# Last feed-forward finished with tokens on partitions, last weight block in two transfers, small inputs joined and issued from ScalarE

## The chip, the cores and the metric

The kernel runs on the 8 cores of one Trainium2 chip, each core on its own part of the sequence, without any exchange between the cores. The metric is the device time of the slowest core in microseconds. Engines are named as in the profile: PE (TensorE), DVE (VectorE), ACT (ScalarE), SP (SyncE, which here only issues transfers), and the 16 DMA engines of a core.

## The reference, cut to what matters

Two layers; each is a SwiGLU feed-forward, a mixer of four branches, and a second SwiGLU feed-forward. Sequence 512, width 1024, D_FF 2816, all float32:

```python
for l in range(DEPTH):
    mod = (silu(c) @ ada_w[l] + ada_b[l]).reshape(b, 9, 1, D_MODEL)     # shifts, scales, gates
    h = modulate(rmsnorm(x, ffn1_norm[l]), sh1, sc1)
    x = x + 0.5 * g1 * swiglu(h, ffn1_wi[l], ffn1_wo[l])
    h = modulate(rmsnorm(x, mix_norm[l]), sh2, sc2)
    x = x + g2 * hybrid_mixer(h, ...)
    h = modulate(rmsnorm(x, ffn2_norm[l]), sh3, sc3)
    x = x + 0.5 * g3 * swiglu(h, ffn2_wi[l], ffn2_wo[l])                # (silu(gate) * up) @ wo
```

The change touches the loading of the inputs and the last line of the last layer.

## The kernel before, in words

Each core computes 64 tokens of the output (CHUNK) and carries 128 tokens of halo ahead of them (T = 192), since attention, pooling and convolutions look back. So every core reads all weights of both layers once, as one stream.

The weight stream consists of 215 blocks of 1 MB (BLOCK = 16 tiles of 128x128 float32; in SBUF 8 KB for each of the 128 partitions), and of 72 blocks of 1 MB with the conditioning matrix (ada_w), which DVE multiplies with cond and sums. Both kinds go into the same 13 slots (ring, ada_buf). SP issues all of them in the order of PLAN: before each it waits until the slot's last content was used (blocks_used, counted by PE, or mod_cols, counted by DVE), lines 530 to 539. A block's arrival is counted on slot_loaded of its slot. Ahead of the stream SP issues, one after another, c, mats, positions, freq, ada_bias, x and par (lines 523 to 528); after the stream's block 31 it issues valid, key_mask and per_window (line 542).

At the start PE spreads c over the partitions (line 971), ACT takes its silu, and DVE works out the rotary angles from positions and freq (lines 1684 to 1695) before its first conditioning block. A feed-forward ahead of the last one keeps channels on partitions or is computed in split halves (hi and lo parts of float32, w_hi and ring_lo). From the tail of the last layer on only 64 tokens are left. There the activations are the stationary operand, and the weights move: halves() gives for each 128-row slice two matmuls of 64 columns stationary and 512 moving (fewer in the narrow rounds), with the two halves of the output's 1024 columns on partitions 0 to 63 and 64 to 127 of one PSUM bank. Products so have tokens on partitions; for the residual stream x, which has channels on partitions, they are turned back.

tail_ffn(), the last feed-forward, works in four rounds (ROUNDS): gate matmuls, up matmuls, silu on ACT, product on DVE, and a turn of the product to channels on partitions (turn_act on PE, line 944, copied by ACT, line 1122). Then the output product follows (bank "y", 22 slices, 11 blocks). After the last of it ACT copies the bank to y_out (line 1093), PE turns it in four 128x128 transposes (turn_y, line 613), DVE scales and adds it to x in eight steps (update, line 1346), and SP stores x in three pieces of 4, 3 and 1 channel groups (line 546), each as soon as its steps are done. PSUM banks are handed out in the fixed order of the list uses; claim() makes PE wait until the use eight entries earlier was released.

Of the kernel before, what the change touches and what calls it, by code (L numbers as in the profile page):

```python
# [33 lines left out]
CORES = 8  # L34
# [72 lines left out]
assert BLOCKS * BLOCK == LAYERS * LAYER_TILES  # L107

# [124 lines left out]
def trunk_program(nc, io):  # L233
    ctx = ExitStack()
    with ctx:
# [21 lines left out]
        ada_bias = sb("ada_bias", [P, ADA_STEPS])  # L257
        par = sb("par", [P, LAYERS, NPAR])
        freq = sb("freq", [P, 1])
        valid = sb("valid", [P, T])  # L260
        key_mask = sb("key_mask", [P, 2, P])
        per_window = sb("per_window", [P, len(WINDOWS), N])
# [23 lines left out]
        tail_act = [sb(f"tail_act{i}", [P, 512]) for i in range(2)]  # L286
        place[0] = region
# [42 lines left out]
        def sig(name, per_layer=1):  # L330
# [3 lines left out]
        cond_loaded, small_loaded, x_loaded, par_loaded, masks_loaded, out_stored = (  # L334
            sig(n) for n in ("cond_loaded", "small_loaded", "x_loaded", "par_loaded", "masks_loaded", "out_stored"))
# [20 lines left out]
        tail_ffn_done, act_turned = sig("tail_ffn_done"), sig("act_turned")  # L356

# [19 lines left out]
        tail_silu, act_copied = sig("tail_silu"), sig("act_copied")  # L377

# [26 lines left out]
        tail_gated, tail_added, tail_act_ready = sig("tail_gated"), sig("tail_added"), sig("tail_act_ready")  # L405

# [97 lines left out]
        use((l, "y", 1), y_copied, 0, 1)  # L504
        use((l, "act_turn", len(ROUNDS) - 1), act_copied, 0, len(ROUNDS) - 1)
        use((l, "y_turn", 1), x_updated, l, 3 * DK - 1)
# [14 lines left out]
        @block.sync  # L521
        def _(sp):
            sp.dma_start(cond[0:1, :], io["c"]).then_inc(cond_loaded.sem, 16)
            sp.dma_start(mats[:], io["mats"]).then_inc(cond_loaded.sem, 16)
            for dst, src in ((angle_i, "positions"), (freq, "freq"), (ada_bias, "ada_bias")):
                sp.dma_start(dst[:], io[src]).then_inc(small_loaded.sem, 16)
            sp.dma_start(x[:], io["x"]).then_inc(x_loaded.sem, 16)
            sp.dma_start(par[:], io["par"]).then_inc(par_loaded.sem, 16)
            for kind, i, slot, before in PLAN:
                if before is not None:  # L530
                    was, n = before
                    if was == "ada":
                        sp.wait_ge(mod_cols.sem, ADA_BLOCK * (n + 1))
                    else:
                        sp.wait_ge(blocks_used.sem, n + 1)
                if kind == "ada":
                    sp.dma_start(ada_buf[slot][:], io["ada"][i]).then_inc(slot_loaded[slot].sem, 16)  # L537
                else:
                    sp.dma_start(ring[slot][:], io["stream"][i]).then_inc(slot_loaded[slot].sem, 16)
                    if i == MASKS_AFTER:  # L540
                        for dst, src in ((valid, "valid"), (key_mask, "key_mask"), (per_window, "per_window")):
                            sp.dma_start(dst[:], io[src]).then_inc(masks_loaded.sem, 16)
            pieces = ((0, 4), (4, 7), (7, 8))
            for a, b in pieces:
                sp.wait_ge(x_updated.sem, x_updated(LAYERS - 1, 2 * DK + b - 1))
                sp.dma_start(io["out"][:, a:b, :], x[:, a:b, T - CHUNK:]).then_inc(out_stored.sem, 16)
            sp.wait_ge(out_stored.sem, 16 * len(pieces))

        @block.tensor
        def _(pe):  # L550
# [37 lines left out]
            def halves(out, tokens, width, start, stop, done=None):  # L588


                for j in range(2):
                    b, i = divmod(tile[0], BLOCK)
                    if i == 0:
                        slot, nth = SLOT_OF["weights", b]
                        pe.wait_ge(slot_loaded[slot].sem, 16 * nth)
# [341 lines left out]
            def tail_ffn(l):  # L937
# [8 lines left out]

                for r, (_, width) in enumerate(ROUNDS):
                    for side in ("tail_gate", "tail_up"):
# [6 lines left out]
                        if r and side == "tail_gate":  # L955
                            turn_act(r - 1)
                out = claim((l, "y", 1))
# [8 lines left out]
                turn_y((l, "y_turn", 1), 1)  # L966
# [21 lines left out]
        def _(act):  # L988
# [127 lines left out]
            def tail_ffn(l):  # L1116
# [9 lines left out]
                for r, (_, width) in enumerate(ROUNDS):  # L1126
# [5 lines left out]
                    if r:  # L1132
                        copy_act(r - 1)
                copy_act(len(ROUNDS) - 1)
                copy_y(l, 1)
# [95 lines left out]

            act.wait_ge(cond_spread.sem, 2)
# [8 lines left out]
            act.wait_ge(par_loaded.sem, 16)  # L1241
# [12 lines left out]
        def _(dve):  # L1254
# [179 lines left out]

            def tail_ffn(l):
# [6 lines left out]
                update(l, 2)  # L1442

            def mixer(l):
# [3 lines left out]
                if l == 0:  # L1448
                    dve.wait_ge(masks_loaded.sem, 48)
# [232 lines left out]
            dve.wait_ge(small_loaded.sem, 48)  # L1682
# [15 lines left out]
            dve.wait_ge(par_loaded.sem, 16)  # L1698
# [18 lines left out]
def _lay_out(inputs):  # L1717
# [35 lines left out]
    for l in range(LAYERS):  # L1753
# [70 lines left out]
        "ada_bias": f["ada_b"].reshape(-1, P).T,  # L1824
        "c": f["c"].reshape(1, D),
        "freq": np.tile((10000.0 ** (-np.arange(0, HD, 2, dtype=np.float32) / HD)).astype(np.float32), 4)[:, None],
        "par": np.stack(par, axis=1),
# [8 lines left out]
    for c in range(CORES):  # L1836
# [7 lines left out]
            "valid": np.broadcast_to(real.astype(np.float32), (P, T)),  # L1844
            "key_mask": np.broadcast_to(np.where(keys, 0.0, -1e30).astype(np.float32), (P, 2, P)),
            "per_window": np.broadcast_to((1.0 / np.stack(seen)).astype(np.float32), (P, len(WINDOWS), N)),
# [19 lines left out]
```

## Time and profile before

| what | value |
|---|---|
| time, median of 2 runs | 929.47 us (929.03 to 929.91) |
| profiled execution, its time | 929.25 us |
| profiled execution, span of its slowest core (core 6) | 927.5 us |
| spans of all cores | 921.5 to 927.5 us |
| read from memory by one core | 302.88 MB |
| mean rate over the span | 327 GB/s |

The span runs from the first to the last instruction of a core; the profiled execution's own time is 1.75 us more than the span of its slowest core. Rows below are of core 6 unless their group says another. Shares of the DMA are the mean of 16 engines.

### The profile page before, as it was taken

To read this page: it belongs to the slowest core of one execution; us is meant where nothing else is said; L and a number is where in the kernel's file an instruction comes from. 1 tells how busy PE (TensorE), PEld (TensorE's weight loads), DVE (VectorE), ACT (ScalarE), POOL (GpSimd) and SP (SyncE) were. 2 spreads that over 40 slices of the span, in tenths; PEclk is the share of its full clock that TensorE was granted. 3 is DMA by queue.
4 is the path that set the end of the run, shared out by engine and by line. 5 is a ranking of instruction groups with operands and counts; after the bars stand their busy time and mean duration, and the time that the engine had idled before them with its cause. 6 is when DMAs were issued, how large, how long until landed. Compare 5 with 4: busy or idle time off the path is not lost.

```text
span 927.5 us, 11454 instructions; the slowest of 8 cores (921.5 to 927.5 us)
## 1 busy us (share of the span) xinstructions
PE 768.7 (83%) x4575; PEld 627.6 (68%) x4575; DVE 536.0 (58%) x1119; ACT 263.5 (28%) x432; POOL 0.2 (0%) x4
## 2 busy tenths in 40 slices
PE   3198997999799869989799987999899955776765
PEld 2197887899799869989687765887699611231231
DVE  5744543443579976543799868989679853110000
ACT  2100100000111034211686757877511130030000
POOL 0000000000000000000000000000000000000000
PEclk9599999999999989999799999999999988879999
DMA  8999999999999999999999999999998999999994
GB/s 261 341 334 338 336 338 335 336 337 334 335 333 336 327 338 338 337 329 328 334 336 342 330 340 331 341 335 330 342 341 287 316 339 340 342 336 326 342 331 156
DMA packets 43750, 303.88 MB, mean 328 GB/s; under 512 B 5937, under 2 KB 6577, under 8 KB 6962
## 3 DMA queue, kind: packets, MB, share of 16 engines
q1 hardware_dynamic: 43698, 303.16, 97.3%
q8 instruction: 36, 0.59, 0.3%
q14 instruction: 16, 0.13, 0.0%
HBM read 302.88 MB, written 0.26 MB: 327 GB/s over the span
## 4 chain that ended last, share of the span: by engine, by line
DMA 51%; PE 31%; DVE 11%; ACT 3%; SPq 2%; issue 2%; DVEq 0%; ACTq 0%
DMA ring<-stream_in 48%; PE bank L579 15%; PE bank L682 5%; PE bank L683 4%; PE bank L684 4%; DMA ada_buf<-ada_in 3%; DVE ada_buf L1272 3%; DVE conv_out L1472 2%; DVE odd_taps L1472 2%; SPq L537 1%; DVE ring_lo L1317 1%; ACT w_hi L1006 1%; PE bank L622 1%; PE bank L597 1%; ACT square L996 0%
## 5 line engine op out<-in xcount | busy, mean ns | idle before, releaser
L579 PE MATMUL bank<-h,ring 128*128 128x128 f32 (+2 forms) x2176 | 311.3, 304 | 49.2 <-ACT h L1024 29.9
L579 PEld LDWEIGHTS bank<-h,ring 128*128 128x128 f32 x2176 | 302.6, 197 | 59.5 <-ACT h L1024 27.1
L1272 DVE SCALAR_TENSOR_TENSOR ada_buf<-ada_buf,cond 128x1024 f32<-128x1024 f32 x144 | 171.7, 1219 | 9.6 <-DMA ada_buf<-ada_in 9.4
L1317 DVE TENSOR_TENSOR ring_lo<-ring,w_hi 128x1024 fp32r<-128x1024 f32 x132 | 155.1, 1222 | 20.7 <-ACT w_hi L1006 18.8
L1006 ACT ACTIVATE w_hi<-ring 128x1024 fp32r<-128x1024 f32 x132 | 135.1, 1058 | 57.9 <-DMA ring<-stream_in 30.1
L597 PE MATMUL bank<-ring,h 128*64 128x512 f32 (+2 forms) x384 | 79.1, 553 | 34.5 <-DMA ring<-stream_in 32.6
L682 PE MATMUL bank<-w_hi,h_hi 128*128 128x512 f32 x192 | 74.3, 387 | 13.2 <-DVE ring_lo L1317 6.7
L597 PEld LDWEIGHTS bank<-ring,h 128*64 128x64 f32 x384 | 26.8, 146 | 83.8 <-issue 42.4
L684 PE MATMUL bank<-ring_lo,h_hi 128*128 128x512 f32 x192 | 73.3, 382 | 0.0
L683 PE MATMUL bank<-w_hi,h_lo 128*128 128x512 f32 x192 | 73.1, 381 | 0.0
L1346 DVE SCALAR_TENSOR_TENSOR x<-bank,mod_gate,x 128x128 f32<-128x128 f32 (+2 forms) x48 | 13.7, 335 | 94.5 <-PE bank L579 48.4
L579 PE MATMUL bank<-first_act,ring 128*128 128x192 f32 x352 | 58.5, 327 | 3.9 <-DMA ring<-stream_in 3.9
L579 PEld LDWEIGHTS bank<-first_act,ring 128*128 128x128 f32 x352 | 57.1, 190 | 5.3 <-DMA ring<-stream_in 4.0
L1366 DVE TENSOR_TENSOR first_act<-silu,bank 128x192 f32<-128x192 f32 x22 | 7.8, 355 | 78.5 <-ACT silu L1047 78.5
L682 PEld LDWEIGHTS bank<-w_hi,h_hi 128*128 128x128 f32 x192 | 37.1, 193 | 23.2 <-issue 9.3
L1047 ACT ACTIVATE silu<-bank 128x192 f32<-128x192 f32 x22 | 7.3, 331 | 128.5 <-PE bank L579 128.5
L683 PEld LDWEIGHTS bank<-w_hi,h_lo 128*128 128x128 f32 x192 | 37.2, 194 | 6.6
L684 PEld LDWEIGHTS bank<-ring_lo,h_hi 128*128 128x128 f32 x192 | 37.0, 193 | 6.9
L682 PE MATMUL bank<-w_hi,act_hi 128*128 128x512 f32 x88 | 35.6, 405 | 3.9 <-DVE ring_lo L1317 3.9
L1472 DVE SCALAR_TENSOR_TENSOR conv_out<-z,par,conv_out 128x128 f32<-128x128 f32 (+1 forms) x120 | 37.7, 314 | 0.0
L1440 DVE TENSOR_TENSOR tail_act<-tail_act,bank 128x512 f32<-128x512 f32 (+2 forms) x4 | 2.1, 521 | 61.1 <-PE bank L597 61.1
L1472 DVE SCALAR_TENSOR_TENSOR odd_taps<-z,par,odd_taps 128x128 f32<-128x128 f32 (+1 forms) x112 | 35.2, 314 | 0.0
(179 smaller groups left out, 649.6 us busy)
## 6 DMA issues: line engine op xcount, KB each, us to landing
ring<-stream_in SPq DMA_DIRECT2D x215, 1024.0 KB, 28.1
ada_buf<-ada_in SPq DMA_DIRECT2D x72, 1024.0 KB, 26.6
x<-x_in SPq DMA_DIRECT2D x1, 768.0 KB, 6.8
mats<-mats_in SPq DMA_DIRECT2D x1, 256.0 KB
per_window<-per_window_in SPq DMA_DIRECT2D x1, 256.0 KB, 26.2
par<-par_in SPq DMA_DIRECT2D x1, 218.0 KB, 7.5
key_mask<-key_mask_in SPq DMA_DIRECT2D x1, 128.0 KB, 26.6
out_x<-x SPq DMA_DIRECT2D x1, 128.0 KB, 2.0
```

The source lines that it names most:

```text
L537: sp.dma_start(ada_buf[slot][:], io["ada"][i]).then_inc(slot_loaded[slot].sem, 16)
L579: mm = nc.tensor.matmul(out, ring[slot_at(b)][:, i, :], rhs, start=start, stop=stop)
L597: mm = nc.tensor.matmul(out[CHUNK * j:CHUNK * j + CHUNK, :], tokens, ring[slot_at(b)][:, i:i + width, :].rearrange("p i m -> p (i m)"), st ...
L622: mm = nc.tensor.matmul(out, ones, square[:, m, t0:], start=m == 0, stop=m == DK - 1)
L682: release(nc.tensor.matmul(result, a1, w1, start=first, stop=False))
L683: release(nc.tensor.matmul(result, a2, w1, start=False, stop=False))
L684: return nc.tensor.matmul(result, a1, w2, start=False, stop=last)
L1006: S.activation(w_hi[g % HI_BUFS][:], ring[slot_at(b)][:, i:i + HALF_BLOCK, :], ACT.Copy).then_inc(hi_done.sem, 1)
L1272: V.scalar_tensor_tensor(w, w, 1.0, cond[:], ALU.mult, ALU.mult, accum_out=mods[:, i:i + 1]).then_inc(mod_cols.sem, 1)
L1317: V.tensor_tensor(ring_lo[slot_at(b)][:, i:i + HALF_BLOCK, :], ring[slot_at(b)][:, i:i + HALF_BLOCK, :], w_hi[g % HI_BUFS][:].bitcast(F32) ...
L1346: V.scalar_tensor_tensor(x[:, m, t0:], y, mod_gate[:, g, m:m + 1], x[:, m, t0:], ALU.mult, ALU.add).then_inc(x_updated.sem, 1)
L1472: ins = V.scalar_tensor_tensor(sums[t % 2], src, w, sums[t % 2], ALU.mult, ALU.add)
```

## The change: what it does

1. At the start SP issues only mats ahead of the stream. ACT issues c, x, positions, and one joined transfer "small" (ada_bias, par of both layers and freq in one tensor, 581 numbers for each partition). The three masks become one transfer of 960 numbers for each partition, at the same place of SP's order.
2. The last weight block is issued as two transfers of 8 tiles each, 4 KB for each partition; PE waits for the second (end_loaded) ahead of its first tile.
3. In tail_ffn() PE forms, after round 1, x with tokens on partitions (x_tok, 8 matmuls against the identity) and a row of the gates 0.5 * g3 for every token (gate_row, 2 matmuls of ones against diagonals that DVE builds in end_gate() after round 0). ACT copies both to SBUF in round 2.
4. After the output product DVE multiplies the bank with gate_row and adds x_tok, each in two halves of 256 columns, and SP stores each half when it is added. The copy of y, its turn on PE, and the eight steps of update() are gone. The output tensor has tokens on partitions, and the host only reshapes it.

```diff
@@ sync engine, start and end
-            sp.dma_start(cond[0:1, :], io["c"]).then_inc(cond_loaded.sem, 16)
             sp.dma_start(mats[:], io["mats"]).then_inc(cond_loaded.sem, 16)
-            for dst, src in ((angle_i, "positions"), (freq, "freq"), (ada_bias, "ada_bias")):
-                sp.dma_start(dst[:], io[src]).then_inc(small_loaded.sem, 16)
-            sp.dma_start(x[:], io["x"]).then_inc(x_loaded.sem, 16)
-            sp.dma_start(par[:], io["par"]).then_inc(par_loaded.sem, 16)
             for kind, i, slot, before in PLAN:
...
                 if kind == "ada":
                     sp.dma_start(ada_buf[slot][:], io["ada"][i]).then_inc(slot_loaded[slot].sem, 16)
+                elif i == BLOCKS - 1:
+                    sp.dma_start(ring[slot][:, 0:BLOCK - DK, :],
+                                 io["stream"][i][:, 0:BLOCK - DK, :]).then_inc(slot_loaded[slot].sem, 16)
+                    sp.dma_start(ring[slot][:, BLOCK - DK:, :], io["stream"][i][:, BLOCK - DK:, :]).then_inc(
+                        end_loaded.sem, 16)
                 else:
                     sp.dma_start(ring[slot][:], io["stream"][i]).then_inc(slot_loaded[slot].sem, 16)
                     if i == MASKS_AFTER:
-                        for dst, src in ((valid, "valid"), (key_mask, "key_mask"), (per_window, "per_window")):
-                            sp.dma_start(dst[:], io[src]).then_inc(masks_loaded.sem, 16)
-            pieces = ((0, 4), (4, 7), (7, 8))
-            for a, b in pieces:
-                sp.wait_ge(x_updated.sem, x_updated(LAYERS - 1, 2 * DK + b - 1))
-                sp.dma_start(io["out"][:, a:b, :], x[:, a:b, T - CHUNK:]).then_inc(out_stored.sem, 16)
-            sp.wait_ge(out_stored.sem, 16 * len(pieces))
+                        sp.dma_start(masks[:], io["masks"]).then_inc(masks_loaded.sem, 16)
+            for c in range(2):
+                cols = slice(256 * c, 256 * c + 256)
+                sp.wait_ge(end_added.sem, c + 1)
+                sp.dma_start(io["out"][:, cols], end_x[:, cols]).then_inc(out_stored.sem, 16)
+            sp.wait_ge(out_stored.sem, 32)
@@ TensorE, halves()
+                    if tile[0] == END_TILE:
+                        pe.wait_ge(end_loaded.sem, 16)
@@ TensorE, tail_ffn()
+                def by_token():
+                    out = claim((l, "x_tok"))
+                    pe.wait_ge(x_updated.sem, x_updated(l, 2 * DK - 1))
+                    for i in range(4):
+                        for j in range(2):
+                            mm = nc.tensor.matmul(out[CHUNK * j:CHUNK * j + CHUNK, i * P:i * P + P],
+                                                  x[:, 4 * j + i, OUT[l]:], ident, start=True, stop=True)
+                    mm.then_inc(x_tok_done.sem, 1)
+                    out = claim((l, "gate_row"))
+                    for j in range(2):
+                        pe.wait_ge(end_diag_ready.sem, j + 1)
+                        mm = nc.tensor.matmul(out[CHUNK * j:CHUNK * j + CHUNK, :], ones[:, 0:CHUNK], end_diag[j][:],
+                                              start=True, stop=True)
+                    mm.then_inc(gate_row_done.sem, 1)
...
                         if r and side == "tail_gate":
                             turn_act(r - 1)
+                    if r == 1:
+                        by_token()
...
-                turn_y((l, "y_turn", 1), 1)
@@ ScalarE, tail_ffn()
+                    if r == 2:
+                        act.wait_ge(x_tok_done.sem, 1)
+                        S.activation(x_tok[:], bank_of[l, "x_tok"][:], ACT.Copy).then_inc(x_tok_copied.sem, 1)
+                        act.wait_ge(gate_row_done.sem, 1)
+                        S.activation(gate_row[:], bank_of[l, "gate_row"][:], ACT.Copy).then_inc(gate_row_copied.sem, 1)
                 copy_act(len(ROUNDS) - 1)
-                copy_y(l, 1)
@@ ScalarE, start
+            act.dma_start(cond[0:1, :], io["c"]).then_inc(cond_loaded.sem, 16)
+            act.dma_start(x[:], io["x"]).then_inc(x_loaded.sem, 16)
+            act.dma_start(angle_i[:], io["positions"]).then_inc(positions_loaded.sem, 16)
+            act.dma_start(small[:], io["small"]).then_inc(small_loaded.sem, 16)
             act.wait_ge(cond_spread.sem, 2)
@@ VectorE, tail_ffn()
+            def end_gate(l):
+                g, c = 3 * l + 2, (l * MODS + 8) * DK
+                dve.wait_ge(mods_done.sem, l * MODS + 9)
+                V.tensor_scalar(mod_gate[:, g, :], mods[:, c:c + DK], 0.5, None, ALU.mult).then_inc(gate_coef.sem, 1)
+                dve.wait_ge(gate_coef.sem, gate_coef(l, 2))
+                for j in range(2):
+                    V.tensor_tensor(end_diag[j][:].rearrange("p (i f) -> p i f", i=4),
+                                    ident.unsqueeze(1).broadcast_to((P, 4, P)),
+                                    mod_gate[:, g, 4 * j:4 * j + 4].unsqueeze(2).broadcast_to((P, 4, P)),
+                                    ALU.mult).then_inc(end_diag_ready.sem, 1)
...
+                    if r == 0:
+                        end_gate(l)
-                update(l, 2)
+                dve.wait_ge(gate_row_copied.sem, 1)
+                dve.wait_ge(y_done.sem, y_done(0, 1))
+                halves = [slice(256 * c, 256 * c + 256) for c in range(2)]
+                for cols in halves:
+                    V.tensor_tensor(end_y[:, cols], bank_of[l, "y", 1][:, cols], gate_row[:, cols],
+                                    ALU.mult).then_inc(end_scaled.sem, 1)
+                dve.wait_ge(x_tok_copied.sem, 1)
+                for c, cols in enumerate(halves):
+                    dve.wait_ge(end_scaled.sem, c + 1)
+                    V.tensor_tensor(end_x[:, cols], end_y[:, cols], x_tok[:, cols], ALU.add).then_inc(end_added.sem, 1)
@@ VectorE, start
-            dve.wait_ge(small_loaded.sem, 48)
+            dve.wait_ge(positions_loaded.sem, 16)
+            dve.wait_ge(small_loaded.sem, 16)
```

## Rows read from the trace of the kernel before

**Rows 1.** The page: busy time, the span in 40 slices, shares of the chain.

```profile
PE 768.7 (83%) x4575; PEld 627.6 (68%) x4575; DVE 536.0 (58%) x1119; ACT 263.5 (28%) x432; POOL 0.2 (0%) x4
...
DMA  8999999999999999999999999999998999999994
GB/s 261 341 334 338 336 338 335 336 337 334 335 333 336 327 338 338 337 329 328 334 336 342 330 340 331 341 335 330 342 341 287 316 339 340 342 336 326 342 331 156
...
DMA 51%; PE 31%; DVE 11%; ACT 3%; SPq 2%; issue 2%; DVEq 0%; ACTq 0%
```

**Rows 2.** Windows, core 6: length, busy us (count) by engine, PE clock, DMA share, GB/s.

```profile
700.00:720.00 20.00, 20.00 (x176) 19.52 (x175) 19.18 (x57) 1.84 (x3) 0.00 (x0) 1.00 0.78 267
760.00:850.00 90.00, 60.66 (x240) 20.31 (x240) 17.68 (x42) 9.82 (x25) 0.00 (x0) 0.85 1.00 337
```

**Rows 3.** Timeline of SP and ACT, the start.

```profile
0.73 1.28 ACT L1234 ACT_TABLE_LOAD   x1 [0.73 <-PEq L1857]
0.74 0.34 SPq L523 DMA_DIRECT2D cond<-c_in  x1
1.14 0.37 SPq L524 DMA_DIRECT2D mats<-mats_in  x1
...
3.91 6.36 SPq L537 DMA_DIRECT2D ada_buf<-ada_in  x9
```

**Rows 4.** Windows of the start, core 6.

```profile
3.00:9.00 6.00, 3.78 (x4) 1.17 (x4) 1.42 (x5) 1.09 (x2) 0.00 (x0) 1.00 0.91 205
...
16.00:26.00 10.00, 0.00 (x0) 0.00 (x0) 7.75 (x13) 1.52 (x2) 0.00 (x0) 0.67 0.99 333
```

**Rows 5.** Timeline of DVE, the start.

```profile
7.44 0.26 DVE L1684 CAST k_sq<-angle_i 128x192 f32<-128x192 int32 x1 [6.58 <-DMA ada_bias<-ada_bias_in]
...
14.42 1.23 DVE L1272 SCALAR_TENSOR_TENSOR ada_buf<-ada_buf,cond 128x1024 f32<-128x1024 f32 x1 [1.85 <-DMA ada_buf<-ada_in]
```

**Rows 6.** Timeline of the end, all engines.

```profile
917.56 1.94 PE L597 MATMUL bank<-ring,act_in 128*64 128x512 f32 x8 [0.49 <-DMA ring<-stream_in]
...
920.09 1.94 PE L597 MATMUL bank<-ring,act_in 128*64 128x512 f32 x8 [0.59 <-DMA ring<-stream_in]
...
922.07 0.60 ACT L1093 ACTIVATE y_out<-bank 128x512 f32<-128x512 f32 x1 [26.80 <-PE bank L597]
...
922.72 0.66 PE L613 MATMUL bank<-mats,y_out 128*128 128x128 f32 x4 [0.69 <-ACT y_out L1093]
923.48 1.63 DVE L1346 SCALAR_TENSOR_TENSOR x<-bank,mod_gate,x 128x64 f32<-128x64 f32 x8 [33.52 <-PE bank L613]
924.37 1.51 SPq L546 DMA_DIRECT2D out_x<-x  x3
```

**Rows 7.** Windows of the last microseconds of the stream, core 6.

```profile
916.00:920.00 4.00, 3.01 (x14) 0.66 (x10) 0.00 (x0) 0.00 (x0) 0.00 (x0) 1.00 0.05 23
```

**Rows 8.** Timeline of PE on core 4, the last group of the output product.

```profile
914.09 1.94 PE L597 MATMUL bank<-ring,act_in 128*64 128x512 f32 x8 [0.60 <-DMA ring<-stream_in]
```

**Rows 9.** DVE instructions of the shapes that the change adds.

```profile
749.21 0.69 DVE L1599 TENSOR_TENSOR probs<-probs,soft 128x512 f32<-128x512 f32 x1
749.82 0.28 DVE L1617 TENSOR_TENSOR window<-u 128x127 f32<-128x127 f32 x1
...
883.07 0.42 DVE L1440 TENSOR_TENSOR tail_act<-tail_act,bank 128x256 f32<-128x256 f32 x1 [10.22 <-PE bank L597]
```

**Rows 10.** Issues of the stores: KB, us to landing.

```profile
out_x<-x SPq DMA_DIRECT2D x1, 128.0 KB, 2.0
...
out_x<-x SPq DMA_DIRECT2D x1, 32.0 KB, 1.7
```

**Rows 11.** Matmuls of the rows formed earlier: ns min/median/max.

```profile
L654 PE MATMUL bank<-diag,mats x20: 592/618/643, 72.9 to 126.5; 128*64 128x512 f32 x20
```

**Rows 12.** What PE waited for, 868 to 920 us: us in total, times, longest.

```profile
PE bank L597 <- DMA ring<-stream_in: 16.8, 16, 2.0
```

## What I predict, and how it is worked out

> **What bounds the kernel now.** I read the page first. No engine is the bound as a whole: PE is busy 83% of the span, and the strip of the DMA shows nine tenths or more in every slice but the first and the last, at 326 to 342 GB/s except for two slices near 700 us [rows 1]. The chain gives 51% to DMA, 31% to PE and 11% to DVE [rows 1]. So the stream sets the pace, and a change in its total duration is worth its full size only if the stream starts earlier, idles less, carries fewer bytes, or has less behind its last byte. Then the windows: between 700 and 720 us PE is busy all the time and the stream falls to 267 GB/s at a share of 0.78, because the 13 slots are full; from 760 us on the share is 1.00 again at 337 GB/s [rows 2]. Up to that dip both stream and compute hang on deliveries, so what the stream gains at the start is carried through. Bytes are the same after the change. There are therefore two places: the first 10 us and the last 10.
>
> **Start.** SP issues cond at 0.74, mats at 1.14, and the first conditioning block at 3.91 [rows 3]. With only mats ahead of it the first block is issued at about 0.74 + 0.37 + 0.04 = 1.15, which is 2.76 us earlier. That is the upper bound of what the start can give. What is moved goes to ACT: four issues, by the rows of SP about 0.43 + 0.04 each, 1.8 us in all. ACT has a table load of 1.28 us there at 0.73 [rows 3]; whichever of the two comes first, x, c, positions and small are issued by 3.8 us. Behind ACT's issues are queued the silu of cond and the squares of x, neither needed before the first conditioning product at 14.42 or the first weights long after it. DVE's angle work starts at 7.44, and its first conditioning product at 14.42 [rows 5], 1.85 us after it was free; so positions and small may land up to 1.8 us later at no cost, and beyond that DVE catches up, since a block costs it two instructions of 1.2 us and the stream needs 3.1 us (1.05 MB at 333 GB/s) to bring the next.
>
> Does an earlier issue make an earlier stream? From 3 to 9 us the engines are busy at a share of 0.91 but move only 205 GB/s, against 333 later [rows 4]. That is (333 - 205) x 6 / 333 = 2.3 us of stream lost while small rows are carried (4 bytes for freq, 0.5 to 2 KB for the others, by the shapes). If large rows fill in beside them, nearly all of the 2.3 comes back; if the engines' time is the small rows' own, only freq's 128 rows of 4 bytes and one further set of short rows go away, near nothing. I take 1.5 us, above the middle, because the same rows are now issued beside 8 KB rows and not ahead of them, and because two of six sets vanish. Bounds 0 and 2.76.
>
> The Trainium skill, "DMA: Bandwidth & Descriptors", section "Issuing engines are not separate DMA queues", says that transfers started by different engines end up on the same 16 DMA engines and interleave there, and that issuing from more than one saves only the sequencer's time. By that rule the start is worth nothing wherever the 16 are already at work, as the share of 0.91 suggests; that is my first rival.
>
> **Masks.** Three transfers become one of 960 numbers a partition, the same bytes. The ninth to eleventh slice of the strip, where they are issued and land, run at 337, 334 and 335 GB/s like their neighbours [rows 1], so nothing is to be seen; I take 0.1 us, bounds 0 and 0.3 (1% of a 23 us slice). DVE's wait for them is long satisfied.
>
> **Last block.** PE starts on it at 920.09 and takes 1.94 us for eight records; its group before started at 917.56, and PE was idle only 0.59 us between [rows 6]. In the last 4 us the DMA share is 0.05 at 23 GB/s [rows 7]: one engine of the 16 (1/16 = 0.06) is still carrying its part, and a block needs of it 65.5 KB / 23 to 26 GB/s = 2.5 to 2.8 us, which is the 2.53 us between the two groups. So the first half of the block lands about 1.27 us ahead of the second. PE is by then still in the group before, until 919.50. It can begin at 919.50 and end at 919.50 + 1.94 = 921.44 plus about 0.1 for the wait between the halves, against 922.03. The gain is thus not half a group (0.97) but the idle time, 0.59, less 0.1: I take 0.5. Core 4, the fastest, has the same 0.60 ahead of its last group [rows 8]. Bounds: +0.6; downwards, if 4 KB rows run on that engine as poorly as the mixed rows at the start (205 for 333), the last 2.5 us become 4.1, and the sum is 0.6 - 1.6 = -1.0.
>
> **What follows the last matmul.** Before: 922.03, copy on ACT 0.60 from 922.07, turn on PE 0.66 from 922.72, eight updates 1.63 from 923.48, to 925.11; issues from 924.37 to 925.88 [rows 6], of which the third begins near 925.4, since SP is still on the second; it lands 1.7 later [rows 10], 927.1, and the span ends at 927.5. That is 5.5 us after the last matmul. After: DVE starts 0.04 after it. A product of 128x256 with a PSUM operand is 0.42 [rows 9], and one instruction follows another of 128x512 after 0.61 where its duration is 0.69 [rows 9], so 0.08 overlaps and the four follow at 0.34: products at +0.04 and +0.38, sums at +0.72 and +1.06, ends at +1.14 and +1.48. SP issues at +1.17, is busy 0.41, issues again at about +1.6, and 128 KB take 2.0 to land [rows 10]: +3.6, and with the same 0.4 behind it +4.0. Gain 5.5 - 4.0 = 1.5; I take 1.4, since each added wait may cost some hundredths. Bounds: 0.9 (if the sums don't overlap with the products at all and the second store is held up 0.3) and 1.9 (stores in long rows landing in 1.7).
>
> **Work added, costed at nothing.** PE: x_tok is eight matmuls of 128 columns, two times the four turns of 0.66 [rows 6], 1.3 us; gate_row is four records at 592 to 643 ns whose pitch is a good quarter us [rows 11], 1.1 us. These 2.4 us stand before round 2 at about 872. From 868 to 920 PE waits 16.8 us for the stream in 16 waits, of up to 2.0 [rows 12], so it has caught up after three or four blocks, long before the end. Without that cover the cost is 2.4 us. Behind by_token on PE stand the matmuls of round 2, and behind those the release of slots; the blocks still to be issued find others in flight. ACT: two copies of 0.60 [rows 6] in round 2, placed behind copy_act, when both banks have long been written; behind them stands the silu of round 3. DVE: two products of 128x512, 0.69 each [rows 9], and a small one after round 0, with the product of round 1 next, a round later. Waits for x_updated, mods_done, gate_row_copied and x_tok_copied are satisfied tens of microseconds ahead.
>
> **The sum.** 1.5 + 0.1 + 0.5 + 1.4 = 3.5 us. The profiled execution took 929.25 (span 927.5 and 1.75 around it), 0.2 below the median of the two runs shown, so 929.25 - 3.5 = 925.75; I say 925.8.
>
> **Rivals.** (a) The start gives nothing: the share of 0.91 between 3 and 9 us speaks for it, the 205 GB/s against it. Then 929.25 - 2.0 = 927.2. It is also what the skill's rule would make of the edit.
> (b) The start gives all: the stream begins 2.76 us earlier and loses nothing to small rows. For it speaks the full rate from 16 us on [rows 4]; against, that x's and small's rows still have to be carried. Then 925.8 - 1.3 = 924.5, or 924.0 if the stores in long rows are quicker too.
> (c) Slower than before: the stream reaches the dip earlier, but compute between the split feed-forward and 720 us, which is PE's (20.00 us busy of 20.00 [rows 2]), doesn't come earlier in step, or the slowest core meets a lower clock in it. On core 6 the dip already costs (337 - 267) x 20 / 337 = 4.2 us [rows 2]. If it grows once more by that much, the result is 925.75 + 4.2 = 929.9; it decides from 3.5 us on. Against it: both are driven by the same deliveries before, and a stream that comes earlier by 1.5 can lose only these 1.5 there, if nothing else changes.
> (d) The split of the last block does harm (-1.0): 927.3. It falls together with (a) in its time.
>
> **How the numbers follow.** Forecast with its bounds (924.9 to 926.6): 0.50. (a) or (d): 0.28. (b): 0.12. (c): 0.10. All of them together reach from 923.7 (2.76 + 0.3 + 0.6 + 1.9 = 5.6) to about 930. A range of 8 in 10 leaves out most of (c) and the outer part of (b): 923.3 to 928.4, with half a microsecond for the scatter between executions (929.03 to 929.91 before). A measurement of this kernel can tell a change from none at about 2%, 18.6 us; every case is far inside. Faster by over 2%: 0.01; within: 0.98; slower by over 2%: 0.01.
>
> **What would show it.** SP's first block issued near 1.15; GB/s between 3 and 9 us well above 205 (near 280 for 1.5 us, unchanged for (a)); the first conditioning product ahead of 14.42. The last two groups of four records without idle time but for 0.1; about 4.0 us from the last matmul to the end of the span; the third to last thing on the chain a DVE sum and not a turn. In the middle: the dip near 700 us of the slowest core no deeper than 267 GB/s. The prediction is wrong if the stream's last byte comes less than 1 us earlier though it started earlier, which would put the cause into the dip (c) or the lone engine's backlog at the end, which fills the last 4 us on core 6 [rows 7] and whose length I can't derive.

## The result, and the profile after

The changed kernel took 924.82 us in the median (44 runs), the kernel before 928.33 us (42 runs) beside it. The ratio is 0.9958 with a 95% interval of [0.9945, 0.9971]: 3.9 us less by this ratio, between 2.7 and 5.1 (the medians lie 3.5 us apart). The forecast was 925.8 from 929.25, 3.5 us less.

The parts are each worth about what such a ratio can resolve, so below they are read from the traces, and, for times, from the span of every core in every execution. For the second, I take the pairs of cores (0 and 1, 2 and 3, ...) whose mean granted clock stayed at 0.938 or more, and the mean of their spans with two standard errors, since in other pairs the clock was lower and the span longer by more than any part of this change is worth (in one execution 930.6 and 928.8 us at 0.92, where the other cores took 918.8 to 923.5 at 0.94 to 0.95). They are called undisturbed below. Any cut between 0.935 and 0.943 gives the same differences within 0.1 us.

The page of the profile after, its slowest core (core 4). Busy time by engine, then the strip and the head of the chain:

```profile
span 922.7 us, 11483 instructions; the slowest of 8 cores (919.1 to 922.7 us)
...
PE 766.6 (83%) x4591; PEld 625.4 (68%) x4591; DVE 536.6 (58%) x1117; ACT 264.1 (29%) x433; POOL 0.2 (0%) x4
...
GB/s 273 335 335 333 336 338 338 335 337 339 331 336 338 339 334 339 337 333 328 336 340 336 332 339 342 334 332 329 342 343 308 285 338 343 338 327 336 340 340 200
...
DMA 44%; PE 36%; DVE 14%; ACT 4%; issue 2%; SPq 0%; ACTq 0%; DVEq 0%
```

The first slice moves 273 GB/s against 261 [rows 1]; the rest of the strip is the same within its scatter, the two slices of the dip included (308 and 285 against 287 and 316). The windows of the start and of the dip say it more closely:

```profile
3.00:9.00 6.00, 3.78 (x4) 1.16 (x4) 0.00 (x0) 2.02 (x3) 0.00 (x0) 1.00 0.99 253
...
700.00:720.00 20.00, 20.00 (x171) 19.13 (x170) 18.22 (x53) 1.05 (x2) 0.00 (x0) 1.00 0.84 280
```

253 GB/s where there were 205 [rows 4]; 280 in the dip where there were 267 [rows 2]. These are the slowest core of each profile, which is not the same core. In the mean of the eight cores it is 238 against 196 GB/s between 3 and 9 us, and 310 against 312 in the dip, no difference. A core has on average 10.58 MB at 36 us after the start, against 10.25 (windows up to 36 us, GB/s times length): 0.33 MB more, which at 334 GB/s are 1.0 us.

The timeline of the start, all issues:

```profile
0.73 0.53 ACTq L1265 DMA_DIRECT2D cond<-c_in  x1
0.74 0.38 SPq L534 DMA_DIRECT2D mats<-mats_in  x1
...
1.17 4.99 SPq L543 DMA_DIRECT2D ada_buf<-ada_in  x9
1.30 0.36 ACTq L1266 DMA_DIRECT2D x<-x_in  x1
1.69 0.45 ACTq L1267 DMA_DIRECT2D angle_i<-positions_in  x1
2.17 0.45 ACTq L1268 DMA_DIRECT2D small<-small_in  x1
2.65 1.28 ACT L1271 ACT_TABLE_LOAD   x1 [2.65 <-issue]
```

The stream's first block is issued at 1.17 and not at 3.91 [rows 3], as worked out; ACT issues first and loads its table afterwards. But what ACT issued comes late. The issues with their KB and the time to landing, then DVE's first instructions:

```profile
x<-x_in ACTq DMA_DIRECT2D x1, 768.0 KB, 10.4
...
small<-small_in ACTq DMA_DIRECT2D x1, 290.5 KB, 18.0
```

```profile
20.28 0.26 DVE L1745 CAST k_sq<-angle_i 128x192 f32<-128x192 int32 x1 [19.42 <-DMA small<-small_in]
...
25.33 1.22 DVE L1309 SCALAR_TENSOR_TENSOR ada_buf<-ada_buf,cond 128x1024 f32<-128x1024 f32 x1
```

small needs 18.0 us to land; DVE begins its angles at 20.28 instead of 7.44 and its conditioning products at 25.33 instead of 14.42 [rows 5]. In the mean of the cores the first weight product comes at 47.2 us against 43.3.

The end, PE and what follows it:

```profile
912.63 1.94 PE L609 MATMUL bank<-ring,act_in 128*64 128x512 f32 x8 [0.91 <-DMA ring<-stream_in]
...
915.05 3.65 PE L609 MATMUL bank<-ring,act_in 128*64 128x512 f32 x16 [0.49 <-DMA ring<-stream_in]
...
918.83 0.76 DVE L1497 TENSOR_TENSOR end_y<-bank,gate_row 128x256 f32<-128x256 f32 x2 [32.56 <-PE bank L609]
919.50 0.75 DVE L1502 TENSOR_TENSOR end_x<-end_y,x_tok 128x256 f32<-128x256 f32 x2
919.94 0.82 SPq L556 DMA_DIRECT2D out_x<-end_x  x2
```

The last two groups of eight records are one group of 16 in 3.65 us, without the 0.59 us of idle time between them [rows 6]. The last matmul ends at 918.70 and the span at 922.7: 4.0 us, where there were 5.5. In the mean of the eight cores it is 3.94 against 5.45.

### The profile page after: what moved, and what is told of

It is laid out like the page before. It is cut to its first block, busy times and chain, and to the rows that moved or that the text cites. A ratio compares the mean times of both kernels' runs of the same rounds, so it can differ in the third digit from the quotient of the medians.

```text
span 922.7 us, 11483 instructions; the slowest of 8 cores (919.1 to 922.7 us)
## 1 busy us (share of the span) xinstructions
PE 766.6 (83%) x4591; PEld 625.4 (68%) x4591; DVE 536.6 (58%) x1117; ACT 264.1 (29%) x433; POOL 0.2 (0%) x4
## 4 chain that ended last, share of the span: by engine, by line
DMA 44%; PE 36%; DVE 14%; ACT 4%; issue 2%; SPq 0%; ACTq 0%; DVEq 0%
DMA ring<-stream_in 42%; PE bank L589 21%; DVE ada_buf L1309 5%; PE bank L694 4%; PE bank L695 4%; PE bank L696 4%; DMA small<-small_in 2%; DVE conv_out L1532 2%; DVE ring_lo L1354 2%; DVE odd_taps L1532 2%; ACT w_hi L1035 1%; PE bank L609 1%; ACT square L1025 1%; DVE rms L1320 0%; ACT L1042 0%
## 5 line engine op out<-in xcount | busy, mean ns | idle before, releaser
L1532 DVE SCALAR_TENSOR_TENSOR conv_out<-z,small,conv_out 128x128 f32<-128x128 f32 (+1 forms) x120 | 37.5, 313 | 0.0
L1204 ACT ACTIVATE gate_sig<-bank,small 128x128 f32<-128x128 f32 x32 | 11.5, 367 | 82.3 <-PE bank L589 82.3
## 6 DMA issues: line engine op xcount, KB each, us to landing
x<-x_in ACTq DMA_DIRECT2D x1, 768.0 KB, 10.4
```

The costliest lines, as they stand in the source:

```text
L1204: S.activation(gate_sig[i % 2][:], bank_of[l, BRANCHES[b], m][:, 0:N], ACT.Sigmoid, bias=par_col(l, "b_gate", which * DK + m)).then_inc(si ...
L1532: ins = V.scalar_tensor_tensor(sums[t % 2], src, w, sums[t % 2], ALU.mult, ALU.add)
```

## The experiments

**First, the parts one by one, and a changed order of ACT's issues.** Start alone:

```diff
 # kernel before, with
+            act: c, x, positions, small          (SP keeps mats, then the stream)
-            sp: c, positions, freq, ada_bias, x, par
```

> The kernel before with the start's part alone: mats alone on SP, then the stream; c, x, positions and the joined small issued by ACT. Masks, last block and end as before. My forecast for this part was 1.5 us. Theory A (the stream gains only what fills the engines beside the small rows): 36 us after the start a core has 0.3 MB more than before (before: 10.25 MB, mean of the eight cores), the last matmul group ends 0.7 to 1.2 us earlier in the mean of the cores, time 0.7 to 1.2 us less. Theory B (the late landing of small, 18 us after its issue in the changed kernel, delays the first weights' use by 4 us and deepens the dip near 715 us): the time is the same as before or more, with the bytes at 36 us up all the same.

Split alone:

```diff
 # kernel before, with
+                elif i == BLOCKS - 1:   # two transfers of 8 tiles, the second on end_loaded
```

> The kernel before with its last weight block in two transfers and nothing else. Forecast for this part: 0.5 us. If one lone DMA engine brings the last blocks at 2.53 us each, the two groups of the last blocks run without idle time between them but some 0.1 us, and the gain is the 0.60 us of idle time ahead of the last group. If the shorter rows cost that engine, the last half lands later and the idle time ahead of it is 0.5 us or more: no gain, up to 1.0 us loss.

The end on tokens alone, with the joined masks:

```diff
 # changed kernel, with
-            act.dma_start(...)  x4, small joined
+            sp.dma_start(...)  x7, as before
-                elif i == BLOCKS - 1:
```

> The kernel before with the end on tokens (x_tok, gate_row, products and sums in halves, two stores) and the joined masks; start and last block as before. Forecast: from the end of the last matmul to the end of the span 4.0 us against 5.45, so 1.4 to 1.5 us less; idle time ahead of the last group 0.60 as before. A rival would be that the 2.1 us which PE spends on the two extra products reach the end: then the gain is near zero or a loss of 0.6 us.

Another order of issues:

```diff
 # changed kernel, ACT's issues
-  c, x, positions, small
+  c, small, positions, x
```

> The changed kernel with ACT's issues in the order c, small, positions, x (before: c, x, positions, small). Theory A: small lands some 5 us earlier, DVE's first conditioning product comes at about 20 us and not at 25.4, the first weight product 3 to 4 us earlier than 47.2, and the time is that of the changed kernel within 0.3 us, since the stream is never short of free slots before 700 us. Theory B (late compute costs): 0.5 to 2 us less than the changed kernel, with a shallower dip between 710 and 720 us (mean of the cores in the changed kernel: 290 GB/s).

Measured. The ratios to the kernel before all include 1: 1.0014 [0.9967, 1.006], 0.9989 [0.9951, 1.0027], 0.9987 [0.9956, 1.0017] and 0.9991 [0.9955, 1.0027]. The slowest core's time doesn't tell such parts apart. The mean spans of the undisturbed pairs and the traces do (each trace number is the mean of eight cores):

| kernel | mean span | against before | MB at 36 us | last matmul to end | first weight product |
|---|---|---|---|---|---|
| before, same chip | 923.70 +- 0.37 | | 10.25 (first profile) | 5.45 | 43.3 |
| start alone | 922.51 +- 0.59 | -1.2 +- 0.7 | 10.63 | 5.45 | 47.2 |
| split alone | 922.47 +- 0.63 | -1.2 +- 0.7 | 10.27 | 5.47 | 43.0 |
| end on tokens alone | 921.68 +- 0.62 | -2.0 +- 0.7 | 10.24 | 3.86 | 43.2 |
| changed, small ahead of x | 919.49 +- 0.69 | -4.2 +- 0.8 | 10.61 | 3.87 | 42.1 |

In the traces each part shows only in its own column. The spans of the three parts alone add up to 4.4 +- 1.5, of which the masks, joined in the third, are a share that was not tried alone. The split's trace shows the closed gap; PE on core 7 of that kernel (with the turn of y still behind the last matmul):

```profile
914.97 1.94 PE L606 MATMUL bank<-ring,act_in 128*64 128x512 f32 x8 [1.86 <-DMA ring<-stream_in]
917.37 3.65 PE L606 MATMUL bank<-ring,act_in 128*64 128x512 f32 x16 [0.47 <-DMA ring<-stream_in]
921.72 0.66 PE L622 MATMUL bank<-mats,y_out 128*128 128x128 f32 x4 [0.70 <-ACT y_out L1102]
```

The start alone gives its gain in spite of first weight products 4 us later, so theory B of that run (lateness eats all of the gain) is not borne out by the spans. small ahead of x landed in 9.2 us instead of 17.5 to 18.5, and brought the weight product back by 5 us; what that is worth is asked below, beside the changed kernel itself.

Whether the earlier bytes are still ahead behind the dip, these profiles do not show. Between 710 and 720 us a core moved, in the mean of the eight, 256 GB/s with the start alone and 273 with small ahead of x, but 313 with the split alone and 316 with the end alone, all four on this chip. So the dip was deeper where the stream had started early, by 50 GB/s, which over 10 us are 0.5 MB, more than the lead at 36 us. Windows added up to 760 us give 252.0 and 252.4 MB for the two early starts and 252.1 and 251.9 for the other two; the cores of one execution differ so much that each of these means is open by 0.3 to 1.1 MB. The last matmul of the start alone ended 0.5 us earlier than in the profile before, where 0.7 to 1.2 were expected. For the start's gain in time there are thus only the spans.

**Second, the queue, and the engine that seemed to lag.**

The yardstick is the changed kernel unaltered:

> The changed kernel itself, beside the next three on the same chip, so that they have a yardstick: mean span of its undisturbed cores 3.5 us below that of the kernel before.

```diff
 # changed kernel, with
-            act.dma_start(angle_i ...); act.dma_start(small ...)
+            sp.dma_start(angle_i ...); sp.dma_start(small ...)     (behind mats, ahead of the stream)
```

> The changed kernel with positions and small issued by SP between mats and the stream (c and x stay on ACT); the stream's first block is issued 0.9 us later than in the changed kernel. Theory A (only the issue queue decides when small lands: behind the stream's blocks of the other queue it waits its turn, ahead of them it doesn't): small lands within 6 us, DVE starts its angles near 6 us and its conditioning products at the first block's landing, 11 to 14 us, first weight product at 40 to 42 us; bytes at 36 us as in the changed kernel less 0.1 MB. Time: equal to the changed kernel within 0.5 us if an early compute is worth nothing, 0.7 to 1.5 us less if it keeps slots free near 715 us.

```diff
 # changed kernel, weight blocks BLOCKS-4 to BLOCKS-1
+                        for p, q in ((0, 120), (120, 128)):
+                            sp.dma_start(ring[slot][p:q, a:b, :], io["stream"][i][p:q, a:b, :])
```

> The changed kernel, with each of the last four weight blocks split by partitions as well: 120 partitions in one transfer and 8 in another, all counted on semaphores of their own. Theory A: the engine that alone brings the last blocks at 2.53 us each is the one that takes the last 8 partitions of 128, and a transfer over 120 partitions leaves it out; then the stretch at the end with a DMA share of 0.06 shrinks from about 5 us to under 2, and the time is 3 to 5 us less than the changed kernel. Theory B: the lone engine is another one, or the lag is spread over several: the stretch stays or grows by up to 1 us, and the time is the same or up to 1 us more.

```diff
 # kernel before, SP's issues ahead of the stream
-  c, mats, positions, freq, ada_bias, x, par
+  c, mats, positions, small, x
```

> The kernel before with freq, ada_bias and par joined to small, but all inputs still issued by SP ahead of the stream (c, mats, positions, small, x): two issues fewer, the stream's first block 0.94 us earlier. It separates the joining from the second queue. If the gain of the start comes from fewer rows and issues, bytes at 36 us are 0.2 to 0.35 MB above the kernel before and the span 0.7 to 1.2 us less, as with the start's part alone; if it comes from the second queue filling the engines, 0.1 MB and 0.3 us at most.

| kernel | ratio to before | mean span | against before | MB at 36 us | first weight product |
|---|---|---|---|---|---|
| before, same chip | | 909.60 +- 0.23 | | | |
| changed | 0.9967 [0.9934, 1.0001] | 906.23 +- 0.37 | -3.4 +- 0.4 | 10.95 | 46.8 |
| small on SP | 0.9971 [0.9937, 1.0005] | 905.96 +- 0.33 | -3.6 +- 0.4 | 10.88 | 40.8 |
| partitions 120 and 8 | 1.0042 [1.001, 1.0074] | 912.57 +- 0.41 | +3.0 +- 0.5 | 10.96 | 46.9 |
| joined, all on SP | 0.9997 [0.9953, 1.004] | 909.37 +- 0.35 | -0.2 +- 0.4 | 10.80 | 41.3 |

This chip was 1.5% quicker as a whole (909.60 against 923.70). The changed kernel's gain is -3.4 +- 0.4 here. Bringing the first weight product forward by 6.0 us is worth 0.3 +- 0.5 us, nothing that can be seen. (small itself landed 8.1 us after its issue on SP, not within the 6 that were expected.)

Joining alone brings the stream's first block forward to 2.94 us and is worth 0.2 +- 0.4 us. The changed kernel is 3.1 +- 0.5 us below it. Of these the end behind the last matmul accounts for 1.6 (5.44 to 3.88) and the closed gap for 0.6, which leaves, as an estimate, 1.0 +- 0.5 us for the second queue; by bytes at 36 us it is less, 0.15 MB or 0.45 us. In the same way the changed kernel's 3.4 +- 0.4 leaves 1.2 +- 0.4 for the whole start, the same as the start alone on the other chip. So the spans point to the move to ACT as the larger share of the start's gain, and the bytes do not settle it: no profile of the kernel before was taken on this chip.

The partition split did the opposite of what theory A expects. Windows of its slowest core, ahead of those blocks and in them:

```profile
880.00:886.00 6.00, 3.93 (x18) 1.05 (x16) 0.00 (x0) 0.00 (x0) 0.00 (x0) 1.00 1.00 343
890.00:902.00 12.00, 6.12 (x20) 1.64 (x22) 0.00 (x0) 0.00 (x0) 0.00 (x0) 0.86 0.94 214
```

The DMA share stays at 0.94, but the rate falls from 343 to 214 GB/s: 4.2 MB of such blocks would take 19.6 us instead of 12.2. The engines are nearly as busy and move less; on all eight cores it is 209 to 239 GB/s in this window. This costs 6.3 +- 0.6 us against the changed kernel. A part of it is PE's own on some cores: it waited longer for each block, its clock fell (0.86 in the window above), and on cores 0 and 4 the last 16 records took 5.35 us instead of 3.65.

```profile
904.66 5.35 PE L614 MATMUL bank<-ring,act_in 128*64 128x512 f32 x16 [2.78 <-DMA ring<-stream_in]
```

Theory A had little to win here in any case. On this chip the unaltered changed kernel hardly has the stretch in which one engine works alone. First a window of the changed kernel's first profile (core 4), in the last 4 us before its last matmul ends:

```profile
914.80:916.80 2.00, 1.75 (x8) 0.63 (x10) 0.00 (x0) 0.00 (x0) 0.00 (x0) 1.00 0.07 29
```

Then, on this chip, the windows of its slowest core at the same distance from the last matmul's end (903.87) and right behind:

```profile
900.00:902.00 2.00, 1.78 (x10) 0.65 (x12) 0.00 (x0) 0.00 (x0) 0.00 (x0) 1.00 0.73 297
902.00:904.00 2.00, 1.88 (x10) 0.41 (x6) 0.01 (x1) 0.00 (x0) 0.00 (x0) 1.00 0.01 4
```

A share of 0.73 stands where the same kernel had 0.07 in its first profile, and the kernel before 0.05 [rows 7]. So the lone engine's backlog seems to belong to the chip or the execution and not to the kernel, and which engine lagged stays open. The split of the last block doesn't hang on it: in the changed kernel the last 16 records are one group on all eight cores here too, and in the kernel with the inputs joined on SP, whose last block is whole, the idle time ahead of the last group is 0.58 to 0.77.

**Third, the idle time of the split, the cover of the added products, and a candidate.**

```diff
 # changed kernel, with
+   positions and small on SP; the last three blocks each in two transfers; second store issued by ACT
```

> A candidate to beat both: the changed kernel with positions and small issued by SP ahead of the stream, the last three weight blocks each in two transfers of 8 tiles (in the changed kernel only the last), and the second store issued by ACT. Working: with one block split PE ends 1.35 us after the last half's landing, with the block before split as well 0.97 us after it, so 0.3 to 0.4 us; the second store issued 0.1 us earlier; small's place 0 to 0.3 us. Together 0.4 to 0.8 us less than the changed kernel; if more and smaller transfers cost the stream, up to 0.5 us more than it.

```diff
 # changed kernel, with
-                elif i == BLOCKS - 1:   # and the wait on end_loaded
```

> The changed kernel with its last block in one transfer again. The two last groups of eight records come apart again by 0.6 us of idle time, and the mean span of undisturbed cores is 0.5 to 0.6 us above the changed kernel's on the same chip; no difference would say that the idle time was not the split's to win.

```diff
 # changed kernel, TensorE
-                    if r == 1:
-                        by_token()
                 for kk in range(FK): ...          # output product
+                by_token()                        # and ACT's two copies behind copy_act
```

> The changed kernel with x_tok and gate_row formed behind the last matmul of the output product and not after round 1, ACT's two copies behind them. If they are free where the change puts them because PE waits for the stream there, they cost their full length here: 2.1 us on PE, of which DVE's first product needs all, and 0.6 to 1.2 us of copies: the end behind the output product's last matmul grows from 3.9 to 6.5 to 7 us, the time by 2.6 to 3.2 us.

> The start's part alone once more, on the chip of the three others. If its first run was right (1.2 us less by the mean span of undisturbed cores, 0.38 MB more at 36 us), it is again 0.8 to 1.5 us below the kernel before; with the joining alone worth 0.2 us, the rest is the second queue's.

Measured. On this third chip the mean granted clock was below 0.93 on nearly all cores in all four kernels, and the times decide nothing: ratios to the kernel before of 1.004 [0.9984, 1.0097], 1.0016 [0.9942, 1.0089], 1.0015 [0.9955, 1.0076] and 1.0043 [0.998, 1.0107]. What remains are the traces of the stretches, in which the clock was full.

Without the split (core 0), the gap is back, 0.60 us:

```profile
912.83 1.94 PE L601 MATMUL bank<-ring,act_in 128*64 128x512 f32 x8 [0.48 <-DMA ring<-stream_in]
915.36 1.94 PE L601 MATMUL bank<-ring,act_in 128*64 128x512 f32 x8 [0.60 <-DMA ring<-stream_in]
```

Without the cover (core 0), the two products stand in the path:

```profile
915.92 1.05 PE L964 MATMUL bank<-mats,x 128*64 128x128 f32 x16
916.80 1.04 PE L970 MATMUL bank<-end_diag,mats 128*64 128x512 f32 x4
917.01 0.60 ACT L1163 ACTIVATE x_tok<-bank 128x512 f32<-128x512 f32 x1 [28.90 <-PE bank L964]
917.87 0.60 ACT L1165 ACTIVATE gate_row<-bank 128x512 f32<-128x512 f32 x1 [0.26 <-PE bank L970]
918.50 0.75 DVE L1494 TENSOR_TENSOR end_y<-bank,gate_row 128x256 f32<-128x256 f32 x2 [36.02 <-ACT gate_row L1165]
```

From the output product's last matmul to the end it is now 6.17 us in the mean of the cores, against 3.85 in the kernel without the split, which has the cover: 2.3 us, somewhat less than the 2.6 to 3.2 that I had expected, since the copy of x_tok runs beside the second product. So the place after round 1 saves 2.3 us behind the last matmul. That it does so in the kernel's time as well could not be measured on this chip.

With three blocks split (core 0), PE waits for the last half by itself and ends one half behind its landing:

```profile
907.60 3.46 PE L609 MATMUL bank<-ring,act_in 128*64 128x512 f32 x12 [0.40 <-DMA ring<-stream_in]
911.33 2.24 PE L609 MATMUL bank<-ring,act_in 128*64 128x512 f32 x8 [0.27 <-DMA ring<-stream_in]
...
914.80 0.35 SPq L556 DMA_DIRECT2D out_x<-end_x  x1
915.14 0.34 ACTq L1170 DMA_DIRECT2D out_x<-end_x  x1
```

The last eight records take 2.24 us with 0.3 of waiting inside, so PE has no finished half left to work off when the last one lands, as intended. The second store is issued 0.34 us after the first, where the two on SP stand 0.4 apart in the changed kernel (0.82 us for both), and the end behind the last matmul is 3.81 us against 3.85. Whether the 0.4 to 0.8 us that I had expected arrive in the time was not measurable here. The start alone once more has 10.97 MB at 36 us, the same as the changed kernel without the split beside it (10.96): it delivers the same early bytes as there, and its time was not measurable.

## Why the prediction was right, point by point

- **The time.** 924.82 lies 1.0 below the forecast of 925.8. Nearly all of that is the base: I started from one execution at 929.25, and the kernel before took 928.33 in the median of 42. The change itself was forecast at 3.5 and came out between 3.4 and 3.9. That the total fits so well is in part luck, as the largest term was too large by 0.3 to 0.5 us and two of the others were too small by 0.1 each, all inside what the measurement leaves open.
- **The bound.** Right, as far as shown. The gains of the three parts, read singly in the traces, 1.0 (0.33 MB), 0.6 (the idle time) and 1.5 (5.45 to 3.94), make 3.1, and the spans give 3.4 +- 0.4, the ratio 3.9 with 1.2 to either side. That a lead of the start is carried through the dip was argued and not shown: the spans agree with it, the bytes behind the dip don't tell.
- **Start, the sum.** Taken at 1.5, measured at 1.0 by bytes and 1.2 +- 0.7 by spans: too large by about a third, inside its bounds. The rate between 3 and 9 us rose to 253 on the slowest core (238 in the mean), not to the 280 that 1.5 us would need. The working had "small rows" of at most 2 KB in this window and left out x, whose rows are 6 KB (768 KB over 128 partitions) and are the larger part of the 1.2 MB moved in it; x has to be carried as before. Rival (a), no gain, falls for the bytes at 36 us, of which the start alone has 10.63 MB and the two kernels with the old start on the same chip 10.27 and 10.24, and for the time by the spans alone. Rival (b), the full 2.76, falls by both. The rule of the Trainium skill ("DMA: Bandwidth & Descriptors", "Issuing engines are not separate DMA queues") that all issuers share the same 16 engines agrees with the traces in so far as a stream issued 2.74 us earlier came only 1.0 us earlier. It doesn't follow that the second queue is worth nothing: the share of 0.91 didn't mean that the engines moved all they could, since beside the inputs' rows they then moved 253 GB/s instead of 205.
- **Start, what is moved.** Wrong, in the sentence that positions and small may land up to 1.8 us later, with DVE's first conditioning product then ahead of 14.42. It came at 25.33. I had counted the issue times on ACT and not the landings. So the sign that I had named, a first conditioning product ahead of 14.42, failed. The step was harmless: moving the first weight product by 6 us changed the time by 0.3 +- 0.5, which fits the reason that the prediction gives, that DVE catches up with the stream when it starts late.
- **Masks.** The 0.1 us can't be seen, and they were not tried alone; they are joined in the kernel with the end on tokens alone.
- **Last block.** Right in mechanism: the gain is the idle time of 0.59 and not half a group. The 0.1 us that I took off for the wait between the halves isn't there (3.65 us for 16 records, against 1.94 for 8). Rival (d) falls: shorter rows at the end cost nothing that shows, and the span of the split alone, -1.2 +- 0.7, excludes a loss and is compatible with 0.6. The lone engine, from which I worked out when the first half lands, isn't needed for it: the gap closed as well on the chip that hardly had it.
- **After the last matmul.** Right: 4.0 on the slowest core as worked out, 3.94 in the mean, 1.5 us saved for 1.4 taken.
- **Added work.** Right: 2.1 us on PE for the 2.4 taken. Behind the last matmul nothing of it is left; without the cover 2.3 us stand there.
- **Rival (c), the dip.** Not at its size. The ratio shows no loss, and between 710 and 720 us the mean of the eight cores was 290 GB/s against 300 in the kernel before, far from the 4.2 us that the rival needed. In small it is not excluded: with the start alone it was 256, and 273 with small ahead of x, against 313 and 316 with the old start on that chip, 1.5 us of stream. Whether a deeper dip only gives back a lead that the slots couldn't hold, or costs time, these profiles don't tell.
- **The sign of being wrong.** I had called the prediction wrong if the stream's last byte came less than 1 us earlier. The last matmul ended 1.4 +- 1.6 us earlier in the mean of the eight cores, 0.6 of it by the split, so about 0.8 is left for the stream. One profile of each kernel doesn't decide this sign.

## What to carry to other kernels

Where a stream bounds the kernel, read three numbers: the bytes delivered by a fixed early time, the idle time ahead of the last matmul group, and the time from the last matmul to the end; they resolve tenths of a microsecond where the kernel's time resolves whole ones. Splitting the last transfer gives back only PE's idle time ahead of its last group, so look at the group before. Before inputs are moved to a second queue, ask when they will land beside a full first queue, and put the one that is needed first at the head of it. A late input need not cost time, as here, but only an experiment says so. Before an engine's backlog is treated as the kernel's own, look whether it is there on a second chip, too.

## What the runs showed of the hardware that I had not expected

- **A second queue of small rows beside a full queue of large ones.** x, positions and small, issued by 2.2 us, landed near 11.7, 15.8 and 20.2. positions' 96 KB took 4.1 us and small's 290 KB 4.4 us, 24 and 68 GB/s of the 333. That is what comes out if every engine serves the two queues in turn, as many rows of one as of the other: 128 rows of 8 KB + 0.77 KB are 1.15 MB, 3.4 us at 333 GB/s, and of 8 KB + 2.3 KB 1.35 MB, 4.0 us. In the other order small landed at 10.4, positions 3.7 us later and x another 5.9 us later, where the same working gives 5.5 for rows of 6 KB. The time of a transfer there goes by its number of rows more than by its bytes. The Trainium skill, "DMA: Bandwidth & Descriptors", section "Queues, rings and completion order", has each engine go round its queues packet by packet; the landings here agree with it, and don't tell whether such a packet is one row or all eight that an engine has of a transfer. With positions and small on SP's queue, ahead of the stream, small landed 8.1 us after its issue and x, alone on ACT's, 6.9.
- **Transfers over 120 partitions and over 8.** 214 GB/s at a DMA share of 0.94, where 128 partitions gave 343 at 1.00 on the same core just before. The cause wasn't separated: the 120, the 8, or their alternation.
- **An end of the stream that differs between chips.** From 4 to 2 us before its last matmul ended the changed kernel had a DMA share of 0.07 on the slowest core of its first profile and 0.73 on the chip of the second group.
